# A two-layer hybrid block with experts: reordering of weight loads, of the first gather and of the gates' table, halves of the third matrices by rows, stores of the output tile by tile, first tiles turned within the modulation

## The edit

- Ahead of the experts SyncE asks for one of their matrices early: in layer 0 the third of expert 0, once the mixer's output is there; in layer 1 the second of expert 0, once the mixer's products are done. The others follow as before, but expert 1's second matrix waits until the first gather has landed.
- The turned rows of the first pass are scaled half by VectorE and half by ScalarE. The gates' table is made on TensorE (and copied by VectorE) after the first pass's up products, no longer ahead of the first turn. Eight more filler matmuls stand before the first turn.
- The third matrices are loaded in halves of rows instead of halves of columns. TensorE's down products go row block by row block over both column halves, so both banks are done at the end of the pass (one `y_mm` where there were two), and `half_mm` tells that half of the rows is used.
- The output tiles are stored as they are ready, without first waiting until all expert rows have been added (`cy_used`).
- At the start, the first two tiles are turned between the third and the fourth slab of the modulation, the modulation uses other PSUM banks, and the other tiles are turned in the middle and at the end of the V projection's matmuls of each tile instead of three at a time.

```diff
@@ -483,6 +483,9 @@
         def slab_loads(n):
             return len([m for m in range(n % RING, n + 1, RING) if m >= L0_MOD])
 
+        def halves_before(l, p):
+            return 3 * NP * l + max(3 * p - 1, 0)
+
         def w_slot(b, m, *dims):
             return at(((0, 1, 2), (5, 3, 4))[b][m] * SLAB, *dims)
 
@@ -524,22 +527,30 @@
 
                     for half in halves:
                         if m == 2:
-                            cs = slice(half * 512, (half + 1) * 512)
-                            dst = w_slot(e % 2, m, FC, D)[:, :, cs]
-                            src = srcs[m][l, e].rearrange("(p j) n -> p j n", p=P)[:, :, cs]
+                            js = slice(half * 2, half * 2 + 2)
+                            dst = w_slot(e % 2, m, FC, D)[:, js]
+                            src = srcs[m][l, e].rearrange("(p j) n -> p j n", p=P)[:, js]
                         else:
                             js = slice(half * 4, half * 4 + 4)
                             dst = w_slot(e % 2, m, KC, FE)[:, js]
                             src = srcs[m][l, e].rearrange("(p j) n -> p j n", p=P)[:, js]
                         sp.dma_start(dst, src).then_inc(w_full[e % 2][m], 16)
 
+                if l:
+                    sp.wait_ge(od_done, 3 * NQ)
+                    weights(0, 1)
+                else:
+                    sp.wait_ge(hmix_ready, 2 * HC)
+                    weights(0, 2)
+                sp.wait_ge(h_ready, 2 * TT * (l + 1))
+                sp.wait_ge(xn_ready, norm_base[2 * l + 2])
                 weights(0, 0)
                 weights(1, 0)
-                weights(0, 1)
-                weights(0, 2)
+                weights(0, 2 if l else 1)
                 sp.wait_ge(lg_mm, TT * (l + 1))
                 sp.wait_ge(hn_out[0], 16 * (TT // 2) * (l + 1))
                 sp.wait_ge(hn_out[1], 16 * (TT // 2) * (l + 1))
+                sp.wait_ge(x_full[0], 16 * (l * NP // 2 + 1))
                 weights(1, 1)
                 sp.wait_ge(tab_ready, l + 1)
                 weights(1, 2)
@@ -548,17 +559,19 @@
                     freed_down = [e + 2 for e in range(NE - 2) if last_pass(e) == p - 1]
                     if freed:
                         for m, mm in ((0, up_mm), (1, gate_mm)):
-                            sp.wait_ge(half_mm, 2 * (n0 + p) + m + 1)
+                            sp.wait_ge(half_mm, halves_before(l, p) + m + 1)
                             for e in freed:
                                 weights(e, m, (0,))
                             sp.wait_ge(mm, n0 + p + 1)
                             for e in freed:
                                 weights(e, m, (1,))
                     if freed_down:
-                        for half in range(2):
-                            sp.wait_ge(y_mm, 2 * (n0 + p) - 1 + half)
-                            for e in freed_down:
-                                weights(e, 2, (half,))
+                        sp.wait_ge(half_mm, halves_before(l, p) + 3)
+                        for e in freed_down:
+                            weights(e, 2, (0,))
+                        sp.wait_ge(y_mm, n0 + p)
+                        for e in freed_down:
+                            weights(e, 2, (1,))
 
             def moe_overflow(l):
                 flag = sp.value_load(ANY[0:1, 0:1])
@@ -666,15 +679,12 @@
                                      a["od_w_out"][0, :, n * 512:(n + 1) * 512].rearrange("(j p) n -> p j n", p=P))\
                             .then_inc(slab_full[(L1_OUT + n) % RING], 16)
 
-                sp.wait_ge(h_ready, 2 * TT * (l + 1))
-                sp.wait_ge(xn_ready, norm_base[2 * l + 2])
                 moe_weights(l)
 
-                sp.wait_ge(y_mm, 2 * NP * (l + 1))
+                sp.wait_ge(y_mm, NP * (l + 1))
                 sp.wait_ge(tab_ready, l + 1)
                 moe_overflow(l)
                 combine(l)
-            sp.wait_ge(cy_used, 2 * TT)
             for i in range(TT):
                 sp.wait_ge(o_ready, i + 1)
                 sp.dma_start(out[0, i * P:(i + 1) * P, :], H[:, i, :]).then_inc(s_out, 16)
@@ -989,7 +999,7 @@
 
             turned = 0
             for i in range(TT + CT):
-                nxt = min(3 * (i + 1), TT + CT)
+                nxt = min(2 * i + 3, TT + CT)
                 columns(0, lambda i, j: U[:, j, i * P:(i + 1) * P] if i < TT else UC[:, j, (i - TT) * P:(i - TT + 1) * P],
                         range(turned, nxt))
                 turned = nxt
@@ -1111,6 +1121,12 @@
                 nc.scalar.activation(SC[:, 4], SC[:, 4], ACT.Exp).then_inc(gexp_out, 1)
 
             def experts(l):
+                act.wait_ge(x_T, 2 * (l * NP + 1))
+                for j in range(KC // 2, KC):
+                    ins = nc.scalar.activation(
+                        XT[:, 0, j * P:(j + 1) * P], bank(1)[:, (j - 4) * P:(j - 3) * P], ACT.Identity,
+                        scale=gain_x[:, 2 * l + 1, j:j + 1], bias=mod[:, l, 3, j:j + 1])
+                ins.then_inc(xt_ready, 1)
                 for p in range(NP):
                     act.wait_ge(up_mm, l * NP + p + 1)
                     nc.scalar.activation(SL, bank(2), ACT.Silu).then_inc(sl_ready, 1)
@@ -1178,10 +1194,10 @@
                 pe.wait_ge(s_cin, 48)
                 pe.wait_ge(pool_step, 3)
                 pe.wait_ge(s_rows, 16 * (19 + 3))
-                nc.tensor.transpose(bank(3)[:, 0:N_ROWS], small_rows[:], ident[0:N_ROWS, 0:N_ROWS])\
+                nc.tensor.transpose(bank(4)[:, 0:N_ROWS], small_rows[:], ident[0:N_ROWS, 0:N_ROWS])\
                     .then_inc(rows_T, 1)
                 for j in range(KC):
-                    ins = nc.tensor.transpose(bank(6)[:, j * N_VEC:(j + 1) * N_VEC], VEC[:, j::KC],
+                    ins = nc.tensor.transpose(bank(0)[:, j * N_VEC:(j + 1) * N_VEC], VEC[:, j::KC],
                                               ident[0:N_VEC, 0:N_VEC])
                 ins.then_inc(rows_T, 1)
                 pe.wait_ge(silu_ready, 2)
@@ -1192,13 +1208,15 @@
                     w = slab(L0_MOD + n, KC, 512)
                     for j in range(KC):
                         g = 32 * (j % 4)
-                        ins = nc.tensor.matmul(bank(n % 2)[g:g + 32], SILU32[:, j], w[:, j],
+                        ins = nc.tensor.matmul(bank((3, 6)[n % 2])[g:g + 32], SILU32[:, j], w[:, j],
                                                start=j < 4, stop=j >= 4)
                     ins.then_inc(mod_mm, 1)
                     if n < NMOD - 1:
                         spare(4, 7)
                     if n == 2:
                         fold(0)
+                        for i in range(2):
+                            transposes(0, i, at(41984, 2, D))
                 fold(1)
 
             def late_columns(g):
@@ -1231,11 +1249,8 @@
 
             def gla_projections():
                 w = slab(L0_V, KC, GV)
-                turned = 0
+                turned = 2
                 for i in range(TT + CT):
-                    while turned < min(3 * (i + 1), TT + CT):
-                        transposes(0, turned, at(41984, 2, D))
-                        turned += 1
                     if i == 0:
                         slab_in(L0_V)
                     pe.wait_ge(u_ready, i + 1)
@@ -1245,7 +1260,13 @@
                     for j in range(KC):
                         ins = nc.tensor.matmul(bank((2, 3, 6)[i % 3]), u_cols(i, j), w[:, j],
                                                start=j == 0, stop=j == KC - 1)
+                        if j == 3 and turned < TT + CT:
+                            transposes(0, turned, at(41984, 2, D))
+                            turned += 1
                     ins.then_inc(v_mm, 1)
+                    if turned < TT + CT:
+                        transposes(0, turned, at(41984, 2, D))
+                        turned += 1
                     if i == 6 or i == 9:
                         late_columns(i // 3 - 2)
                     if i == 4:
@@ -1573,7 +1594,7 @@
                 nc.tensor.matmul(bank(4)[:, 0:NE], ones, RUN[:, TT - 1], start=True, stop=True).then_inc(pos_mm, 1)
                 spare(4, 2)
                 table_of_rows(TT - 1)
-                spare(6, 2)
+                spare(14, 2)
 
             def table_of_gates(l):
                 pe.wait_ge(gate_rhs, l + 1)
@@ -1657,16 +1678,16 @@
                     weights_in(p, 2)
                     if n0 + p:
                         pe.wait_ge(y_ready, 2 * (n0 + p))
-                    for half in range(2):
-                        for j in range(FC):
+                    for j in range(FC):
+                        for half in range(2):
                             for e, c, n in parts_of(p):
                                 ins = nc.tensor.matmul(bank(5 + half)[c:c + n], HT[:, j * P + c:j * P + c + n],
                                                        w_slot(e % 2, 2, FC, D)[:, j, half * 512:(half + 1) * 512],
```

(30 more changed lines are left out.)

## The computation

```python
for l in range(DEPTH):                       # DEPTH = 2
    u = modulate(rmsnorm(h, norm_mix[l]), m_lat[0], m_lat[1])
    y = even_mixer(...) if l % 2 == 0 else shortconv_mixer(...)
    h = h + m_lat[2] * y
    v = modulate(rmsnorm(h, norm_ffn[l]), m_lat[3], m_lat[4])
    f = hier_moe(v, w_grp, b_grp, w_exp, b_exp, w1, w3, w2)
    h = h + m_lat[5] * f
return rmsnorm(h, norm_final)

# hier_moe, for the rows xb routed to expert e (D = 1024, D_EXPERT = 512):
yb = (silu(xb @ w1[e]) * (xb @ w3[e])) @ w2[e]       # then times the gate, summed per token
```

## The kernel as it stood

| what | value |
|---|---|
| median of 3 runs | 2534.87 us (2527.97 to 2536.31) |
| profiled execution, its own time | 2530.3 us |
| its span | 2528.4 us |
| mean granted TensorE clock | 0.973 |
| TensorE busy | 2361.4 us (93%) |
| VectorE busy | 1092.6 us (43%) |
| ScalarE busy | 338.2 us (13%) |
| GpSimd busy | 158.2 us (6%) |
| TensorE waiting for expert weights, whole span | 6.5 us (up products), 5.6 us (down products) |
| TensorE waiting for normalized tiles to turn, at the start | 4.6 us |
| HBM traffic over the span | 233 GB/s |

### One profiled run, no edit

One profiled execution on the slowest core, in us unless ns is written; L12 is line 12 of the kernel. 1 busy time (PEld: TensorE's weight loads), 2 busy tenths in 40 slices (PEclk: granted clock), 3 DMA queues, 4 the chain that ended last, 5 costly groups with the idle time before them and its releaser, 6 DMA issues. The chain is left out here.

```text
span 2528.4 us, 32830 instructions
## 1 busy us (share of the span) xinstructions
PE 2361.4 (93%) x14163; PEld 1049.8 (42%) x14164; DVE 1092.6 (43%) x2145; ACT 338.2 (13%) x669; POOL 158.2 (6%) x179
## 2 busy tenths in 40 slices
PE   5999999989999999999999799999999999999991
PEld 3455444544545533333333444444555333333330
DVE  2688377757846422222222453343563222222225
ACT  2210333321011100000000320000120000000001
POOL 2000000001000000000000000000000000000000
PEclk8999999999999999999999899999998999999996
DMA  9567100120120799999999611111019999999975
GB/s 330 200 235 253 34 25 26 47 79 33 67 92 34 299 359 405 405 391 407 392 397 373 223 56 33 50 64 36 34 59 331 387 401 403 404 394 407 387 301 230
DMA packets 186892, 574.19 MB, mean 227 GB/s; under 512 B 14783, under 2 KB 39591, under 8 KB 151544
## 3 DMA queue, kind: packets, MB, share of 16 engines
q1 hardware_dynamic: 168648, 526.48, 54.7%
q0 software_dynamic: 18016, 45.31, 4.7%
q10 hardware_dynamic: 80, 0.26, 0.0%
HBM read 550.74 MB, written 38.03 MB: 233 GB/s over the span
## 5 line engine op out<-in xcount | busy, mean ns | idle before, releaser
L1637 PE MATMUL ps<-arena 128*32 128x512 f32 x6144 | 678.7, 594 | 7.1 <-DMA arena<-in_ex_w_dram 6.5
L1637 PEld LDWEIGHTS ps<-arena 128*32 128x32 f32 x6144 | 193.4, 110 | 423.8 <-issue 423.0
L1663 PE MATMUL ps<-arena 128*32 128x512 f32 x3072 | 338.7, 592 | 5.6 <-DMA arena<-in_ex_w_dram 5.6
L2364 DVE TENSOR_SCALAR arena<-ps,gain_x,mod 128x128 f32<-128x128 f32 x384 | 126.9, 403 | 373.4 <-PE ps L1622 373.4
L1766 PE MATMUL ps<-arena 128*128 128x512 f32 x616 | 264.5, 592 | 0.0
L1507 PE MATMUL ps<-arena 128*128 128x512 f32 x512 | 226.4, 596 | 1.6 <-DVE arena L2166 1.6
L1663 PEld LDWEIGHTS ps<-arena 128*32 128x32 f32 x3072 | 105.1, 110 | 230.1 <-issue 230.1
L2396 DVE SCALAR_TENSOR_TENSOR arena<-ps,arena,gates 128x512 f32<-128x512 f32 x96 | 72.1, 751 | 256.3 <-PE ps L1663 256.3
L1766 PEld LDWEIGHTS ps<-arena 128*128 128x128 f32 x616 | 117.0, 190 | 147.3 <-issue 147.3
L1322 PE MATMUL ps<-arena 128*128 128x512 f32 x384 | 167.3, 593 | 0.7 <-issue 0.7
L2372 DVE TENSOR_TENSOR arena<-arena,ps 128x512 f32<-128x512 f32 x48 | 52.7, 1098 | 239.8 <-PE ps L1637 239.8
(11 more groups left out here) (304 smaller groups left out, 2136.9 us busy)
## 6 DMA issues: line engine op xcount, KB each, us to landing
arena<-in_ex_w_dram SPq DMA_DIRECT2D x384, 1024.0 KB, 11.7
arena<-in_mod_w_dram SPq DMA_DIRECT2D x24, 2048.0 KB, 8.8
arena<-expert_rows SPq DMA_DIRECT2D x16, 1024.0 KB, 8.8
arena<-in_od_w_in_dram SPq DMA_DIRECT2D x12, 1024.0 KB, 5.2
arena<-in_x_dram SPq DMA_DIRECT2D x2, 4096.0 KB, 14.7
normed_rows<-arena POOLq DMA_DIRECT2D x16, 512.0 KB, 2.9
arena<-in_ev_w_in_dram SPq DMA_DIRECT2D x3, 2048.0 KB, 13.6
arena<-in_ev_w_in_dram SPq DMA_DIRECT2D x12, 512.0 KB, 4.1
```

The lines of the kernel that those rows point to most:

```text
L1637: ins = nc.tensor.matmul(bank(2 + m)[c:c + n], x[:, j, c:c + n], w_slot(e % 2, m, KC, FE)[:, j], start=j == 0, stop=j == KC - 1)
L1663: ins = nc.tensor.matmul(bank(5 + half)[c:c + n], HT[:, j * P + c:j * P + c + n], w_slot(e % 2, 2, FC, D)[:, j, half * 512:(half + 1) * 51 ...
L2364: ins = V.tensor_scalar(XT[:, b, j * P:(j + 1) * P], bank(j // 4)[:, (j % 4) * P:(j % 4 + 1) * P], gain_x[:, 2 * l + 1, j:j + 1], mod[:, l ...
```

## Timing with the edit

Run time stayed within half a per cent, up by 0.19%.

The changed kernel takes 2536.59 us (median of 20 runs, 2532.26 to 2541.74), the kernel before 2532.24 us (20 runs, 2526.15 to 2536.83). The ratio is 1.0019, 95% interval [1.0011, 1.0026]: 0.2% slower, clear of noise. The prediction was 2547 us.

A forecast was written before the change was run, and what follows sets the result against it. In the expert stages TensorE was taken to set the time, weight transfers close behind. A loss of 20 us less gains of 4, 2 and 2 made 12 us slower: 2547 us, range 2526 to 2560.

The forecast's parts named there:

- The long waits: Ahead of each layer's second expert pass: table at about 881, loads end near 892, TensorE waits 11 us.
- the prediction's own parts (858.5, 16 and 5 us): Layer 0: first pass starts at about 858.5, lasts 16 us, then the gates' table takes its own 5 us.
- The net of the stage's head, 10 us a layer: Start of each expert stage: the wait of 11 us, net of the small gain, costs 10 us a layer, 20 in all.
- Left alone, that gains 2 us a layer: Start of each expert stage: earlier first pass and later gates' matmuls gain 2 us a layer, without SyncE's wait.
- The third matrices in longer contiguous runs, 8 KB for 2: Expert passes: loading third matrices in longer runs may take 2 us of the 12.1 us of waits for weights.
- The end: Kernel's end: stores held back until 2516.29 take 7.89 us to issue; stored as they come, they give 4 us back.
- The start: Kernel's start: most of 4.6 us of waits for turned tiles goes, second fold 3.65 us later; 2 us saved.
- The strongest way to the other side: Expert stages: the weights' stream catches up within a pass or two, most later waits vanish; 2524 us, chance of faster 0.2.

## Afterwards

### Why the prediction was wrong

The changed kernel is 4 us slower than the one before (2536.6 against 2532.2 us, ratio 1.0019), where 12 us were forecast: one large loss and two gains nearly cancel. Each is the difference of two measured times:

| effect | from which runs | us |
|---|---|---|
| gates' table behind the first pass, SyncE's loads queued behind it | changed 2536.6 less changed with the table early 2509.8 | +26.8 |
| third matrices in halves of rows | before 2532.2 to that part alone 2521.3 | -11.0 |
| all the rest (start, end, first gather) | 2521.3 to changed with the table early 2509.8 | -11.5 |

They add up to +4.3 us, as they must, since each row starts where another ends. **The main cause of the loss is SyncE's queue in front of the second pass.** It asks for expert 1's third matrix only when the gates' table is ready, and for expert 2's first matrix behind that, though its slot has been free since the first pass. With the table made behind the first pass's up products it was ready at 875.3 us instead of about 858, the transfers idled from 861 to 876 us for the most part, and TensorE waited 10.8 us in layer 0 and 10.6 us in layer 1. With expert 2's loads asked for ahead of that wait and nothing else changed, the kernel took 2512.6 us and both waits were gone. **That the loss came out at 4 us and not at 12 is due to the third matrices in halves of rows**, which alone made the kernel 11.0 us faster and not 2.

Point by point:

- **The long waits: right in mechanism and size, the size in part by luck.** The prediction had the table at about 881 us, the loads landing near 892 and a wait of 11 us a layer. The waits were 10.84 and 10.6 us, and the mechanism, a queue in order with a late wait in it, is the one that the run with the loads reordered isolates. But the prediction's own parts (858.5, 16 and 5 us) give 879.5 and not 881, and the table was ready at 875.3. From there TensorE had the weights 13.3 us later, at 888.64, and not 11; and it was itself ready only 2.5 us behind the table, at 877.8. The last two differences cancel.
- **The net of the stage's head, 10 us a layer: right in sum, not in parts.** Read off the timelines, 12.1 and 8.3 us were lost from the filler matmuls ahead of the routing's last tile to the third pass, 20.4 us in all against 20. The first pass started 5.9 us earlier in layer 0 and 7.8 in layer 1, counted from that filler, against 6 forecast. What the prediction left out was the clock: the second pass's first 64 matmuls took 9.45 us instead of 7.07 in layer 0 and 8.37 in layer 1.
- **"Left alone, that gains 2 us a layer": not so.** With expert 2's loads asked for first and the table late, the two long waits are gone, and yet that stretch takes 75.4 and 77.0 us in the two layers, against 73.4 and 76.6 in the kernel before. Without a wait of 1.4 us on a matrix in layer 0's first pass, and 2.0 and 1.6 us of slower matmuls at the low clock, it would be 1.4 and 1.2 us shorter. With the table early it takes 72.6 and 74.1 us. The late table has no gain of its own in these runs.
- **The third matrices in longer contiguous runs, 8 KB for 2: the step that failed.** The prediction gave it 2 of the 12.1 us of waits for weights. Alone it made the kernel 11 us faster (ratio 0.9958 [0.9944, 0.9972]) and left 0.4 us of those waits; put back to columns in the changed kernel it cost 9 us. This term, five times too small, is most of the distance between 2547 and 2536.6 us; 2.6 us more is that the kernel before measured 2532.2 us in its 20 runs and not the 2534.9 of the first three. The 3.6 us lost between the layers, for which the prediction had no term, go the other way.
- **Why a term so small on paper was worth 11 us.** From 1000 to 1180 us the sixteen DMA engines were busy all the time in the kernel before, at 401 GB/s; with 8 KB runs in place of 2 KB ones they moved 407 GB/s, 1.5% more, and with the 2 KB runs put back into the changed kernel 401 again. What TensorE needs can be estimated from the same rows. Undisturbed, it takes 22.5 us for a pass, in which 8.4 MB of weights come (201 MB in 24 passes) and 0.7 MB of gathered and scattered rows (5.6 MB in that stretch of eight passes): 404 GB/s. So 401 falls short of it by 0.7%, and 407 is enough. Over some 540 us of one expert stage 1.5% is 8 us by that arithmetic, and the waits there were 5 to 7 us a layer. The prediction saw that the weights run close behind TensorE and still counted a share of the waits, where it should have compared two rates: a stream short by somewhat under 1% loses all its waits when it gains 1.5%. That the waits go with the halves of rows is shown by two runs; that they go by the rate is argued from these figures. The Trainium skill, page "DMA: Bandwidth & Descriptors", section "Why small descriptors are slow (HBM only)", names a fixed overhead of about 3 cycles per packet on trn2, beside one cycle per 32 bytes. An estimate from that page: 2 KB is 64 cycles, so 4.7%, 8 KB 1.2%, and on the third of the weights that changed 1.2% of the stream; the measured 1.5% is near it. The Trainium skill, same page, section "Specifications", has transfers at line rate from 512 B on; here 2 KB runs moved less than 8 KB runs, and the measurement decides.
- **The end: right in kind, too small.** Storing tiles as they come was to give 4 us; the span ends 3.1 us after the last tile is scaled instead of 8.9, which gives 5.9.
- **The start: right in size, not in its parts.** 2 us were forecast, though the prediction's parts as it states them, most of 4.6 us won and 3.65 lost, leave 1 at most. In the changed kernel 2.3 to 2.4 us are read off the timelines: the waits of 4.6 us are gone, a new one of 2.5 us on ScalarE stands ahead of the first product with V's matrix, and the second fold (16 small products of the modulation) comes only 1.5 us later (53.12 against 51.58). In the three other kernels with this start the gain is 2.0 to 3.7 us, so executions differ by more than a microsecond here.
- **The strongest way to the other side** named a stream of weights that catches up so that later waits vanish, with 2524 us. The later waits did vanish, but not through the catching up: with columns put back they were 12.7 us again, in spite of two waits of 11 us. And their going gave 11 us against the head's loss of 20, not all of it.

What stays open: no run took the end, the start or the first gather alone. Of the 3.6 us lost between the layers 0.7 belong to the later evictions and 1.2 to later first expert rows. The other 1.7, eight matmuls near 1460 us that took 5.36 us instead of 3.67, belong to no part of the change that a run isolates: they took 5.37 with the table early and 3.67 with the loads reordered.

### What to carry to other kernels

When one engine issues all loads in program order, moving a producer later moves every load behind its wait: list what stands behind the wait and when its slot came free, and issue those loads first. That alone was worth 24 us here (2536.6 to 2512.6). And where the DMA engines are busy all the time and TensorE still waits a little, compare the stream's rate with the rate that TensorE needs: a gain of 1 to 2% in the transfers can take all the waits, not a share of them.

### What the runs showed that I had not expected

TensorE's clock falls when the gates' table stands behind the first pass, with or without a long wait for weights. In the kernel with the loads reordered, the table's 32 matmuls of 24 columns (3.75 us) and a wait of 1.61 us for the hidden tile stand ahead of pass 1, the granted clock is 0.50 (the 1.2 GHz level) from 876 to 878 us and 0.77 in the 9 us behind, and the 64 matmuls take 9.07 us. In the kernel with the table early the same two windows are granted the full clock (window, length, busy time of TensorE, of its weight loads, VectorE, ScalarE and GpSimd, then the clock, the share of the DMA engines and GB/s):

```profile
876.00:878.00 2.00, 1.69 (x16) 0.84 (x20) 0.17 (x1) 0.60 (x1) 0.00 (x0) 1.00 0.97 287
878.00:887.00 9.00, 9.00 (x84) 3.09 (x80) 1.99 (x7) 0.60 (x1) 0.98 (x1) 1.00 0.74 250
```

Its 64 matmuls take 7.07 us. In the kernel before, with the table in the same place, the low clock falls on the table itself, the filler and the first turn: 0.79 and 0.66 from 852 to 864 us, and 1.00 once the first pass had begun:

```profile
852.00:857.00 5.00, 4.41 (x31) 4.41 (x31) 1.89 (x12) 0.00 (x0) 1.05 (x2) 0.79 1.06 396
857.00:864.00 7.00, 6.68 (x25) 5.16 (x25) 2.52 (x9) 0.00 (x0) 0.99 (x1) 0.66 1.02 413
864.00:871.00 7.00, 6.64 (x64) 1.97 (x64) 0.30 (x1) 0.00 (x0) 0.00 (x0) 1.00 1.04 384
```

So the place of the table decides which matmuls pay for the clock; behind the first pass they are pass 1's, 2.0 us in layer 0 and 1.6 in layer 1 with the loads reordered. What it is about the table's stretch, its small matmuls or the short waits around them, no run separates. By the Trainium skill, page "TensorE: Matmul & The Clock Gate", Part 1, the gate knows two levels, 1.2 and 2.4 GHz; the trace agrees, with 0.50 and 1.00, and the values between fit stretches that hold both.
